# A two-layer decoder step on one core: two rotating buffers for the opening conditioning weights, the small loads on ScalarE's queue, and unread products on constants in three pauses of TensorE

## The chip, the cores and the metric

The kernel runs on one core of a Trainium2 chip. The metric is the device time of one execution in microseconds (us), the median over runs of the same program. A profile of one execution is there too; it has a time of its own.

## The reference, cut to what matters

One inference step of two decoder layers on 320 tokens: 256 of one prompt and 8 samples of 8 tokens. The width is 2048, all in float32. Each layer normalises its input, scales and shifts it by amounts that depend on the sequence, mixes, and adds the gated result back.

```
cond = silu(c)                                   # 9 sequences x 2048
for layer in range(2):
    mod = cond @ ada_w[layer] + ada_b[layer]     # 2048 x 6144 weights
    shift, scale, gate = split(mod, 3)
    h = rms_norm(x, norm_w[layer]) * (1 + scale) + shift
    if layer == 0:                               # attention heads beside gated recurrence
        out = even_mixer(h, ...)                 # w_in 2048 x 6656, w_out 2048 x 2048
    else:                                        # gated short convolution
        out = odd_mixer(h, ...)                  # w_in 2048 x 8192, w_out 2048 x 2048
    x = x + gate * out
return x, new key and value caches, recurrent states, convolution states
```

Before `h` of layer 0 can be made, its shift and its scale are needed, two thirds of the first `ada_w`.

## The kernel before, in words

**Layout.** Activations lie with channels in the 128 partitions and the 320 tokens in the free dimension: a tensor of width 2048 is 16 tiles of 128 x 320. Weights come in chunks of 512 x 256 numbers, 512 KB each: `raw` (four slots) for the projections. ScalarE rounds a chunk to `wh`, VectorE writes the rest, `wl = raw - wh`, and TensorE makes three products for each pair of tiles: high with high, high with low, low with high. One chunk is a "quarter": 24 products of 320 columns (`early_quarter`, L706 to L708; `unit`, L644 to L646).

**Conditioning.** `ada_w` is taken in groups G of 256 columns, four chunks each. A group is 16 products of 256 columns (`ada_chunk`, L684), which the trace shows as 32 instructions since a float32 product is issued as two. Then ScalarE copies the sum (`ada_evac`, L1172), `ada_select` (L718) turns it, and VectorE adds the bias (`mod_first`, L1603). Even G are shifts, odd G scales; groups 2j and 2j+1 serve pair j of the 16 tiles of `h`.

**The opening on TensorE.** It transposes the nine conditioning rows (L726), waits for `x` (`s_xin`) and transposes it in eight pairs of tiles, six transposes a pair (L744). ScalarE squares and copies each pair; TensorE may be two pairs ahead of it. Then come the transposes of the small vectors (L747, L748), group 0, the sum of squares (L734), `ada_select(0)`, the 16 transposes of the convolution state (L757), group 1, `ada_select(1)`. Now VectorE and ScalarE make `h` pair 0, while TensorE waits; then the first half of quarter 0, group 2, the first half of quarter 1, group 3, again a wait for `h` pair 1, and the second halves. From there on a loop over 32 quarters (`NE`) has groups 4 to 15 in between, by the table `ADA_AT`: group 4 in step 1, group 5 in step 2 ahead of quarter 2, groups 6 and 7 in halves over the next four steps, and so on.

**The loads.** SyncE issues nearly all loads from one queue, in program order, and stands where a load has to wait for its buffer. It issues the conditioning rows, `x`, the ten small loads (L364 to L372), groups 0 and 1, chunk `raw` 0, group 2 behind the wait for `s_tp` 3 (the small transposes have been made, since group 2's buffer lies where they read), then group by group with the `raw` chunks in between (`load_ada_chunk`, L390; `load_early`, L397). Group 1 and group 2 have buffers of their own (`ada1`, `ada2`), all other groups use `adaw`: from group 4 on, a chunk of group G waits until TensorE has used the same chunk of group G-1 (`ada_used`).

**The turn between the layers.** After the last output unit TensorE makes the sum of squares (L734) and two groups of conditioning (`ada_accumulate_gap`, L625), then waits for `h` of layer 1. VectorE and ScalarE make it in eight pairs (`modulate`, `low_part`, L1665). The first unit of the odd layer takes each pair as it comes.

Of the kernel before, what the change touches and what calls it, by code (L numbers as in the profile page):

```python
# [29 lines left out]
ALU = mybir.AluOpType  # L30
ACT = mybir.ActivationFunctionType
# [74 lines left out]
def hybrid_step_kernel(nc, a, o):  # L106
# [24 lines left out]
    adaw = sb("adaw", [P, 4, QK, UC])  # L131
# [8 lines left out]
    ident = sb("ident", [P, P])  # L140
# [217 lines left out]
    def _(sp):  # L358
# [2 lines left out]
        for t in range(2):  # L361
            sp.dma_start(xnat[:, t, :], a["x_prompt"][0, t * P:(t + 1) * P, :]).then_inc(s_xin, 16)
        sp.dma_start(xnat[0:NS, 2, :], a["x_sample"].rearrange("b j d -> (b j) d")).then_inc(s_xin, 16)
        sp.dma_start(vnat1[:, 0, :], a["ada_b"].rearrange("l (c p) -> (l c) p", p=P)).then_inc(s_vec, 16)  # L364
        sp.dma_start(vnat2[0:32, 0, :], a["norm_w"].rearrange("l (c p) -> (l c) p", p=P)).then_inc(s_vec, 16)
        sp.dma_start(vnat2[32:80, 0, :], a["odd_conv_w"].rearrange("l i (c p) -> (l i c) p", p=P)).then_inc(s_vec, 16)
        sp.dma_start(vnat2[80:88, 0, :], a["hgrn_lb_logits"].rearrange("l (c p) -> (l c) p", p=P)).then_inc(s_vec, 16)
        for n, name in ((0, "q_norm_w"), (1, "k_norm_w")):
            for half in range(2):
                sp.dma_start(vnat2[88 + n:89 + n, 0, 64 * half:64 * half + 64], a[name]).then_inc(s_vec, 16)  # L370
        sp.dma_start(vnat2[90:91, 0, :], a["hgrn_norm_w"]).then_inc(s_vec, 16)
        sp.dma_start(scnat[:, 0, :], a["state_conv"].rearrange("l b r d -> (l b r) d")).then_inc(s_scin, 16)  # L372

        def load_ada(G, col, layer):

            for s in range(4):
# [3 lines left out]
        def load_ada_chunk(cc):  # L380

            G, s = divmod(cc, 4)
            if G == 2:
                sp.wait_ge(s_tp, 3)
            if G == 3:
                sp.wait_ge(ada_used, s + 1)
            elif G > 3:
                sp.wait_ge(ada_used, 4 * (G - 1) + s + 1)
            buf, landed = (ada1[s][:], s_a1) if G == 1 else (ada2[s][:], s_a2) if G == 2 else (adaw[:, s], s_aq)
            sp.dma_start(buf, w_ada[0][:, QK * s:QK * s + QK, ds(ADA_COL[G] * UC, UC)]).then_inc(landed[s], 16)  # L390

        def load_early(n):
# [224 lines left out]
    def _(pe):  # L617
        mm, tr = nc.tensor.matmul, nc.tensor.transpose

        def ada_accumulate_gap(n):  # L620

            pe.wait_ge(s_ag[n], 64)
            for s in range(4):
                for j in range(4):
                    last = mm(bank[1 + 2 * n][32 * j:32 * j + 32, 0:UC], cond[:, QK * s + j, :], adaw_gap[n][:, s, j, :],  # L625
                              start=(s == 0), stop=(s == 3), skip_group_check=True)
                last.then_inc(ada_used, 1)
# [39 lines left out]
        def ada_accumulate(G, landed=None):  # L667
            pe.wait_ge(ada_out, G)
            for s in range(4):
                pe.wait_ge(s_aq[s], 16 * (G - 1) if landed is None else 16 * landed)  # L670
                for j in range(4):
                    last = mm(bank[0][32 * j:32 * j + 32, 0:UC], cond[:, QK * s + j, :], adaw[:, s, j, :],  # L672
                              start=(s == 0), stop=(s == 3), skip_group_check=True)
                last.then_inc(ada_used, 1)

        def ada_chunk(cc):

            G, s = divmod(cc, 4)
            if G and s == 0:
                pe.wait_ge(ada_out, G)  # L680
            buf = ada1[s] if G == 1 else ada2[s] if G == 2 else adaw[:, s]
            pe.wait_ge((s_a1 if G == 1 else s_a2 if G == 2 else s_aq)[s], 16 * (G - 1) if G > 2 else 16)
# [10 lines left out]
        def early_quarter(n, ks=range(QK)):  # L693

            u, kq = n % NA, n // NA
            if n >= 2:
                pe.wait_ge(bank_free[n % 2], n // 2)
            pe.wait_ge(lo_ready, n + 1)
            for m in range(2):
                out = pproj[:, 2 * (n % 2) + m, 0:T]  # L700
                cs = slice(m * P, m * P + P)
                for k in ks:
                    kk = QK * kq + k
                    if m == 0 and k % 2 == 0:
                        pe.wait_ge(h_ready, kk + 2)
                    mm(out, wh[:, n % 4, k, cs], hh[:, kk, :], start=(k == 0), stop=False)  # L706
                    mm(out, wh[:, n % 4, k, cs], hl[:, kk, :], start=False, stop=False)  # L707
                    last = mm(out, wl[:, n % 4, k, cs], hh[:, kk, :], start=False, stop=(k == QK - 1))  # L708
            if ks[-1] == QK - 1:
                last.then_inc(quarter_used, 1)  # L710

        def ada_select(G, ps=bank[1], first=False, rows=adas):
# [16 lines left out]
        def norm_sum(layer):  # L729
# [3 lines left out]
                pe.wait_ge(ss_done, KC)  # L733
            mm(bank[2][:, 0:T], ones[:], ssq, start=True, stop=True).then_inc(ss_sum, 1)  # L734

        pe.wait_ge(s_xin, 48)
        for j in range(KC // 2):
            if j >= 2:
# [7 lines left out]
        pe.wait_ge(s_vec, 16 * 9)  # L746
        tr(bank[1][:, 0:96], vnat1[:, 0, :], ident[0:96, 0:96])  # L747
        tr(bank[1][:, 96:96 + 91], vnat2[:, 0, :], ident[0:91, 0:91]).then_inc(s_tp, 1)  # L748
# [6 lines left out]
        pe.wait_ge(s_scin, 16)  # L755
        for c in range(KC):
            last = tr(bank[3][:, 16 * c:16 * c + 16], scnat[:, 0, c * P:c * P + P], ident[0:16, 0:16])  # L757
        last.then_inc(s_tp, 1)
# [320 lines left out]
        pe.wait_ge(mod_done, 40)  # L1079
        for n in range(2):  # L1080
            ada_accumulate_gap(n)

        def in1(i, ada):
            first = isinstance(i, int)
            if ada and not first:
                ada_accumulate(42 + i, i + 39)
# [12 lines left out]
            last.then_inc(e_cst, 1)  # L1099
# [31 lines left out]
    def _(act):  # L1131
# [36 lines left out]
        def ada_evac(G, first=False, out=adas, ps=bank[0]):  # L1168
# [2 lines left out]
                act.wait_ge(ada_sel, G)  # L1171
            A(out[:], ps[:, 0:UC], ACT.Copy).then_inc(ada_out, 1)  # L1172

        act.wait_ge(s_tp, 1)
        A(soft[:, 0:KC * NSEQ], bank[0][:, 0:KC * NSEQ], ACT.Sigmoid).then_inc(csig, 1)
        nc.scalar.preload_act_table_set("natural_log_exp_and_others")
        for j in range(KC // 2):
# [8 lines left out]
        act.wait_ge(s_tp, 2)  # L1186
        A(vecs[:, 0:187], bank[1][:, 0:187], ACT.Copy).then_inc(vecs_done, 1)
        act.wait_ge(lb_exp, 1)
        A(lb[:, 1, :], lb[:, 0, :], ACT.Exp).then_inc(lb_exp, 1)
        ada_evac(0, True)  # L1190

        def rsqrt(out, in_):
# [241 lines left out]
            A(hb, acts[:, ds(C_X1 + 2 * u, 2), :], ACT.Square).then_inc(h_sq, 1)  # L1434

        token_rsqrt(0)
        act.wait_ge(s_tp, 3)
        A(sct[:], bank[3][:, 0:256].rearrange("p (c r) -> p c r", c=KC), ACT.Copy).then_inc(s_tpe, 3)
        ada_evac(1)
        split_early(0)  # L1440
        modulate(0, 0, 0)
# [119 lines left out]
    def _(dve):  # L1561
# [50 lines left out]
        def seqs(ap):  # L1612
# [13 lines left out]
        dve.wait_ge(vecs_done, 1)  # L1626
        tt(lb[:, 0, :], lbl, lbl, ALU.subtract).then_inc(lb_exp, 1)

        def newton(y, m, t):

# [588 lines left out]
```

## Time and profile before

| | |
|---|---|
| median of 3 runs | 1397.62 us (1396.19 to 1398.78) |
| the profiled execution, its own time | 1399.48 us |
| its span, first to last instruction | 1397.8 us |
| TensorE busy | 1345.1 us, 96% of the span |
| mean granted TensorE clock | 0.982 |
| VectorE, ScalarE, GpSimd busy | 53%, 42%, 6% |
| moved by DMA | 281.56 MB, 201 GB/s on average |

Time outside the span is 1.7 us. TensorE's instructions are pipelined and their ends modelled, so the distance between two starts tells more than a duration. [...]

### The profile page before, as it was taken

To read this page: it belongs to the slowest core of one execution; us is meant where nothing else is said; L and a number is where in the kernel's file an instruction comes from. 1 tells how busy PE (TensorE), PEld (TensorE's weight loads), DVE (VectorE), ACT (ScalarE), POOL (GpSimd) and SP (SyncE) were. 2 spreads that over 40 slices of the span, in tenths; PEclk is the share of its full clock that TensorE was granted. 3 is DMA by queue.
4 is the path that set the end of the run, shared out by engine and by line. 5 is a ranking of instruction groups with operands and counts; after the bars stand their busy time and mean duration, and the time that the engine had idled before them with its cause. 6 is when DMAs were issued, how large, how long until landed. Compare 5 with 4: busy or idle time off the path is not lost.

```text
span 1397.8 us, 26490 instructions
## 1 busy us (share of the span) xinstructions
PE 1345.1 (96%) x10410; PEld 1240.5 (89%) x10410; DVE 745.0 (53%) x1496; ACT 586.3 (42%) x899; POOL 82.4 (6%) x161
## 2 busy tenths in 40 slices
PE   6689999999999999999999899999999999999997
PEld 3478788888888998989999799999999999999996
DVE  3234557755577877776544664534444444454441
ACT  4333336445565655566333443332333333333331
POOL 4000002000001110010000000000000000000011
PEclk9889999999999999999999999999999999999999
DMA  7799988555465767667779355646556454544451
GB/s 225 252 331 298 304 278 304 171 153 190 137 212 184 251 216 230 198 221 256 253 261 349 115 163 160 208 140 209 156 182 207 132 155 142 151 150 151 161 166 35
DMA packets 264165, 281.56 MB, mean 201 GB/s; under 512 B 9690, under 2 KB 260035, under 8 KB 263443
## 3 DMA queue, kind: packets, MB, share of 16 engines
q1 hardware_dynamic: 258332, 258.81, 58.7%
q0 software_dynamic: 5744, 21.51, 4.7%
q8 instruction: 63, 1.03, 0.3%
q14 instruction: 26, 0.21, 0.0%
HBM read 269.66 MB, written 12.47 MB: 202 GB/s over the span
## 4 chain that ended last, share of the span: by engine, by line
PE 90%; DVE 3%; DMA 3%; ACT 2%; issue 1%; SPq 0%; POOL 0%; ACTq 0%; DVEq 0%; POOLq 0%
PE pproj L644 15%; PE pproj L646 15%; PE pproj L645 15%; PE pproj L662 7%; PE pproj L664 7%; PE pproj L663 7%; PE bank L672 4%; PE pproj L706 3%; PE pproj L707 2%; PE pproj L708 2%; PE bank L684 2%; DMA adaw<-in_ada_w 2%; PE bank L718 1%; PE pproj L744 1%; PE bank L914 1%
## 5 line engine op out<-in xcount | busy, mean ns | idle before, releaser
L644 PE MATMUL pproj<-hh,wh 128*128 128x320 f32 x1216 | 378.8, 312 | 4.7 <-DVE hl L1665 4.7
L646 PE MATMUL pproj<-hh,wl 128*128 128x320 f32 x1216 | 376.8, 310 | 0.0
L645 PE MATMUL pproj<-hl,wh 128*128 128x320 f32 x1216 | 376.8, 310 | 0.0
L1569 DVE TENSOR_TENSOR wl<-raw,wh 128x1024 fp32r<-128x1024 f32 x180 | 219.7, 1225 | 277.0 <-ACT wh L1140 274.6
L1140 ACT ACTIVATE wh<-raw 128x1024 fp32r<-128x1024 f32 x180 | 190.3, 1058 | 344.9 <-PE pproj L646 337.7
L644 PEld LDWEIGHTS pproj<-hh,wh 128*128 128x128 f32 x1216 | 229.2, 189 | 10.1 <-issue 8.1
L645 PEld LDWEIGHTS pproj<-hl,wh 128*128 128x128 f32 x1216 | 229.3, 189 | 0.0
L646 PEld LDWEIGHTS pproj<-hh,wl 128*128 128x128 f32 x1216 | 229.2, 189 | 0.0
L662 PE MATMUL pproj<-hh,wh 128*128 128x320 f32 x640 | 207.7, 324 | 0.0
L663 PE MATMUL pproj<-hl,wh 128*128 128x320 f32 x640 | 199.5, 312 | 0.0
L664 PE MATMUL pproj<-hh,wl 128*128 128x320 f32 x640 | 199.4, 312 | 0.0
L1159 ACT ACTIVATE wh<-raw 128x1024 fp32r<-128x1024 f32 x116 | 122.2, 1056 | 158.1 <-PE pproj L664 128.9
L1586 DVE TENSOR_TENSOR wl<-raw,wh 128x1024 fp32r<-128x1024 f32 x116 | 141.6, 1221 | 75.2 <-ACT wh L1159 74.9
L662 PEld LDWEIGHTS pproj<-hh,wh 128*128 128x128 f32 x640 | 121.7, 190 | 19.5 <-issue 18.0
L663 PEld LDWEIGHTS pproj<-hl,wh 128*128 128x128 f32 x640 | 121.9, 190 | 0.5
L664 PEld LDWEIGHTS pproj<-hh,wl 128*128 128x128 f32 x640 | 121.8, 190 | 0.0
L706 PE MATMUL pproj<-hh,wh 128*128 128x320 f32 x256 | 86.0, 336 | 13.9 <-DVE hl L1665 6.9
L707 PE MATMUL pproj<-hl,wh 128*128 128x320 f32 x256 | 82.1, 321 | 0.0
L708 PE MATMUL pproj<-hh,wl 128*128 128x320 f32 x256 | 82.0, 320 | 0.0
L644 PE MATMUL pproj<-yh,wh 128*128 128x320 f32 x256 | 79.7, 311 | 0.0
L646 PE MATMUL pproj<-yh,wl 128*128 128x320 f32 x256 | 79.1, 309 | 0.0
L645 PE MATMUL pproj<-yl,wh 128*128 128x320 f32 x256 | 79.1, 309 | 0.0
(333 smaller groups left out, 1660.2 us busy)
## 6 DMA issues: line engine op xcount, KB each, us to landing
adaw<-in_ada_w SPq DMA_DIRECT2D x176, 512.0 KB, 7.2
raw<-in_odd_w_in SPq DMA_DIRECT2D x128, 512.0 KB, 3.7
raw<-in_even_w_in SPq DMA_DIRECT2D x104, 512.0 KB, 5.5
raw<-in_even_w_out SPq DMA_DIRECT2D x32, 512.0 KB, 6.1
raw<-in_odd_w_out SPq DMA_DIRECT2D x32, 512.0 KB, 3.3
ada<-in_ada_w SPq DMA_DIRECT2D x8, 512.0 KB, 8.6
s<-in_state_hgrn POOLq DMA_DIRECT2D x8, 512.0 KB, 6.1
out_sh_s<-s POOLq DMA_DIRECT2D x8, 512.0 KB, 4.4
```

The costliest lines, as they stand in the source:

```text
L644: mm(out, wh[:, q, k, cs], oph[:, kk, :], start=(kk == 0), stop=False)
L645: mm(out, wh[:, q, k, cs], opl[:, kk, :], start=False, stop=False)
L646: last = mm(out, wl[:, q, k, cs], oph[:, kk, :], start=False, stop=(kk == KC - 1))
L662: mm(out, wh[:, n % 4, k, cs], hh[:, kk, :], start=(kk == 0), stop=False)
L663: mm(out, wh[:, n % 4, k, cs], hl[:, kk, :], start=False, stop=False)
L664: last = mm(out, wl[:, n % 4, k, cs], hh[:, kk, :], start=False, stop=(kk == KC - 1))
L706: mm(out, wh[:, n % 4, k, cs], hh[:, kk, :], start=(k == 0), stop=False)
L707: mm(out, wh[:, n % 4, k, cs], hl[:, kk, :], start=False, stop=False)
L1140: A(wh[:, q], raw[:, q], ACT.Copy).then_inc(hi_ready, 1)
L1159: A(wh[:, n % 4], raw[:, n % 4], ACT.Copy).then_inc(hi_ready, 1)
L1569: tt(wl[:, q], raw[:, q], wh[:, q].bitcast(F32), ALU.subtract).then_inc(lo_ready, 1)
L1586: tt(wl[:, n % 4], raw[:, n % 4], wh[:, n % 4].bitcast(F32), ALU.subtract).then_inc(lo_ready, 1)
```

## The change

1. SyncE's ten small loads are issued by ScalarE as its first instructions.
2. TensorE makes the transposes of the small vectors and of the convolution state ahead of those of `x`, and ScalarE and VectorE do what follows from them there.
3. Between these and the transposes of `x`, ten products of the identity with itself, 128 columns, are put; nothing reads them.
4. From group 3 on, even groups go to `ada2`, odd ones to `adaw`. A chunk of group G waits for the same chunk of group G-2.
5. `keep_busy(n)`: n products of `ones` with `cond`, 512 columns each, into a bank that nobody reads then. Four stand after `ada_select(1)`, five at the turn, behind `ada_accumulate_gap`.

TensorE, the program's start, before (names are destination<-sources):

```order
2 L726 MATMUL bank<-ident,acts 128x9 x15
3 L744 MATMUL pproj<-ident,acts 128x128 [waits x_landed]
4 L744 MATMUL pproj<-ident,acts 128x128
5 L744 MATMUL pproj<-ident,acts 128x64
6 L744 MATMUL pproj<-ident,acts 128x128 x2
```

and after:

```order
2 L728 MATMUL bank<-ident,acts 128x9 x15
3 L739 MATMUL bank<-ident,acts 128x96 [waits vec_landed]
4 L740 MATMUL bank<-ident,acts 128x91
5 L743 MATMUL bank<-ident,acts 128x16 [waits sc_landed]
6 L743 MATMUL bank<-ident,acts 128x16 x15
7 L746 MATMUL bank<-ident 128x128 x10
8 L755 MATMUL pproj<-ident,acts 128x128 [waits x_landed]
```

The wait for `x` now stands behind two waits for small loads, 18 transposes and ten products.

SyncE's queue from the `raw` chunks 2 and 3 on, before; the fourth row is group 5:

```order
25 L397 DMA raw<-in_even_w_in 128x4x256 x2
26 L390 DMA adaw<-in_ada_w 128x4x256 [waits ada_used] x4
27 L397 DMA raw<-in_even_w_in 128x4x256 [waits lo_ready]
28 L390 DMA adaw<-in_ada_w 128x4x256 [waits ada_used] x4
29 L397 DMA raw<-in_even_w_in 128x4x256 [waits lo_ready]
```

and after, group 4 in the rows 18 to 21, group 5 in row 23:

```order
17 L387 DMA raw<-in_even_w_in 128x4x256 x2
18 L380 DMA ada_0_73<-in_ada_w 128x4x256 [waits ada_used]
19 L380 DMA ada_1_74<-in_ada_w 128x4x256 [waits ada_used]
20 L380 DMA ada_2_75<-in_ada_w 128x4x256 [waits ada_used]
21 L380 DMA ada_3_76<-in_ada_w 128x4x256 [waits ada_used]
22 L387 DMA raw<-in_even_w_in 128x4x256 [waits lo_ready]
23 L380 DMA adaw<-in_ada_w 128x4x256 [waits ada_used] x4
```

The order of the loads is the same. Group 4 goes to the other buffer, and each `ada_used` is waited for at a value lower by four.

```diff
@@ SyncE
-        sp.dma_start(vnat1[:, 0, :], a["ada_b"].rearrange("l (c p) -> (l c) p", p=P)).then_inc(s_vec, 16)
...
-        sp.dma_start(scnat[:, 0, :], a["state_conv"].rearrange("l b r d -> (l b r) d")).then_inc(s_scin, 16)
@@ load_ada_chunk
             if G == 2:
                 sp.wait_ge(s_tp, 3)
-            if G == 3:
+            elif G == 3:
                 sp.wait_ge(ada_used, s + 1)
             elif G > 3:
-                sp.wait_ge(ada_used, 4 * (G - 1) + s + 1)
+                sp.wait_ge(ada_used, 4 * (G - 2) + s + 1)
-            buf, landed = (ada1[s][:], s_a1) if G == 1 else (ada2[s][:], s_a2) if G == 2 else (adaw[:, s], s_aq)
+            buf, landed = (ada1[s][:], s_a1) if G == 1 else (ada2[s][:], s_a2) if G and G % 2 == 0 else (adaw[:, s], s_aq)
@@ TensorE
+        def keep_busy(n):
+            for _ in range(n):
+                mm(bank[2][:, 0:512], ones[:], cond[:].rearrange("p k s -> p (k s)"), start=True, stop=True)
...
+        pe.wait_ge(s_vec, 16 * 9)
+        tr(bank[1][:, 0:96], vnat1[:, 0, :], ident[0:96, 0:96])
+        tr(bank[1][:, 96:96 + 91], vnat2[:, 0, :], ident[0:91, 0:91]).then_inc(s_tp, 1)
+        pe.wait_ge(s_scin, 16)
+        for c in range(KC):
+            last = tr(bank[3][:, 16 * c:16 * c + 16], scnat[:, 0, c * P:c * P + P], ident[0:16, 0:16])
+        last.then_inc(s_tp, 1)
+        for _ in range(10):
+            mm(bank[2][:, 0:P], ident[:], ident[:], start=True, stop=True)
         pe.wait_ge(s_xin, 48)
...
         pe.wait_ge(xc_act, KC)
+        pe.wait_ge(ms_ready, 1)
+        keep_busy(4)
         early_quarter(0, range(0, 2))
...
         for n in range(2):
             ada_accumulate_gap(n)
+        pe.wait_ge(ms_ready, 2)
+        keep_busy(5)
@@ ScalarE
+        act.dma_start(vnat1[:, 0, :], a["ada_b"].rearrange("l (c p) -> (l c) p", p=P)).then_inc(s_vec, 16)
...
+        act.dma_start(scnat[:, 0, :], a["state_conv"].rearrange("l b r d -> (l b r) d")).then_inc(s_scin, 16)
```

## Rows read from the trace of the kernel before

**Rows 1.** The page: busy time, share of the span and instructions, TensorE's part first.
```profile
PE 1345.1 (96%) x10410; PEld 1240.5 (89%) x10410; DVE 745.0 (53%) x1496; ACT 586.3 (42%) x899; POOL 82.4 (6%) x161
```

**Rows 2.** Stages: stretch, length, busy us of each engine, granted clock, DMA share, GB/s.
```profile
13.00:27.70 14.70, 14.66 (x49) 7.48 (x49) 7.17 (x14) 9.10 (x14) 7.94 (x17) 1.00 1.07 322
...
36.40:41.70 5.30, 0.00 (x0) 0.00 (x0) 3.71 (x7) 2.05 (x4) 0.00 (x0) 0.88 0.99 335
41.70:56.10 14.40, 12.44 (x92) 9.03 (x92) 1.31 (x2) 1.44 (x2) 0.00 (x0) 0.69 0.76 241
56.10:61.50 5.40, 0.61 (x4) 0.53 (x5) 2.65 (x7) 3.25 (x6) 0.00 (x0) 0.95 0.99 329
61.50:69.50 8.00, 7.47 (x60) 6.25 (x60) 2.29 (x2) 2.56 (x4) 0.00 (x0) 0.82 0.44 142
69.50:78.40 8.90, 4.17 (x34) 0.83 (x33) 1.31 (x2) 0.92 (x2) 0.00 (x0) 0.59 1.05 348
78.40:83.40 5.00, 5.00 (x30) 5.00 (x26) 1.23 (x1) 1.44 (x2) 0.00 (x0) 0.70 1.10 354
```

**Rows 3.** Waits of TensorE from 0 to 140 us: total us, times, longest.
```profile
PE pproj L744 <- DMA acts<-in_x_sample: 6.9, 1, 6.9
...
PE bank L684 <- DMA adaw<-in_ada_w: 4.7, 4, 2.5
```

**Rows 4.** The same view from 160 to 200 us.
```profile
PE bank L684 <- DMA adaw<-in_ada_w: 1.4, 2, 0.8
```

**Rows 5.** The chain that ended last, opening: start us, us, what.
```profile
13.04 14.69 PE pproj L744 x48
27.73 0.35 PE bank L747
...
32.27 1.09 PE bank L757 x16
...
35.73 0.63 PE bank L718 x4
...
124.48 1.05 PE bank L778 x2
```

**Rows 6.** Timeline, TensorE and ScalarE: start us, us, instruction, [idle before <- releaser].
```profile
4.25 1.84 PE L726 MATMUL bank<-ident,acts 9*128 9x9 f32 x16 [4.25 <-DMA acts<-in_c_sample]
...
28.16 2.92 PE L684 MATMUL bank<-adaw,cond 128*32 128x256 f32 x32
...
33.29 1.93 PE L684 MATMUL bank<-ada,cond 128*32 128x256 f32 x32
...
42.69 0.47 PE L706 MATMUL pproj<-hh,wh 128*128 128x320 f32 x1
42.95 0.47 PE L707 MATMUL pproj<-hl,wh 128*128 128x320 f32 x1
...
64.93 0.31 PE L708 MATMUL pproj<-hh,wl 128*128 128x320 f32 x1
65.08 0.31 PE L706 MATMUL pproj<-hh,wh 128*128 128x320 f32 x1
```

**Rows 7.** DMA issues from 0 to 110 us: size, median us to landing.
```profile
adaw<-in_ada_w SPq DMA_DIRECT2D x30, 512.0 KB, 7.5
...
lmask<-lmask POOLq DMA_DIRECT2D x1, 112.0 KB, 5.9
```

**Rows 8.** SyncE's queue: start us, us until the last of them was issued.
```profile
6.73 0.32 SPq L372 DMA_DIRECT2D acts<-in_state_conv  x1
...
54.86 2.02 SPq L390 DMA_DIRECT2D adaw<-in_ada_w  x4
...
67.19 2.02 SPq L390 DMA_DIRECT2D adaw<-in_ada_w  x4
```

**Rows 9.** Timeline at the turn, VectorE's last part of `h` and TensorE's product.
```profile
808.54 0.82 DVE L1665 TENSOR_TENSOR hl<-soft,hh 128x640 fp32r<-128x640 f32 x1
...
809.41 0.41 PE L644 MATMUL pproj<-hh,wh 128*128 128x320 f32 x1 [0.17 <-DVE hl L1665]
```

More of the change, by code:

```diff
@@ L363, in _ @@
         sp.dma_start(xnat[0:NS, 2, :], a["x_sample"].rearrange("b j d -> (b j) d")).then_inc(s_xin, 16)
-        sp.dma_start(vnat1[:, 0, :], a["ada_b"].rearrange("l (c p) -> (l c) p", p=P)).then_inc(s_vec, 16)
[L365 to L371, printed above, removed]
-        sp.dma_start(scnat[:, 0, :], a["state_conv"].rearrange("l b r d -> (l b r) d")).then_inc(s_scin, 16)
         def load_ada(G, col, layer):
@@ L669, in ada_accumulate @@
             for s in range(4):
-                pe.wait_ge(s_aq[s], 16 * (G - 1) if landed is None else 16 * landed)
+                pe.wait_ge(s_aq[s], 16 * (G - 7) if landed is None else 16 * landed)
                 for j in range(4):
@@ L680, in ada_chunk @@
                 pe.wait_ge(ada_out, G)
-            buf = ada1[s] if G == 1 else ada2[s] if G == 2 else adaw[:, s]
-            pe.wait_ge((s_a1 if G == 1 else s_a2 if G == 2 else s_aq)[s], 16 * (G - 1) if G > 2 else 16)
+            if G == 1:
+                buf = ada1[s]
+                pe.wait_ge(s_a1[s], 16)
+            elif G and G % 2 == 0:
+                buf = ada2[s]
+                pe.wait_ge(s_a2[s], 8 * G)
+            else:
+                buf = adaw[:, s]
+                pe.wait_ge(s_aq[s], 8 * (G + 1) if G else 16)
             for j in range(4):
@@ L745, in _ @@
             last.then_inc(s_xt, 1)
-        pe.wait_ge(s_vec, 16 * 9)
-        tr(bank[1][:, 0:96], vnat1[:, 0, :], ident[0:96, 0:96])
-        tr(bank[1][:, 96:96 + 91], vnat2[:, 0, :], ident[0:91, 0:91]).then_inc(s_tp, 1)
         pe.wait_ge(cond_done, 1)
@@ L754, in _ @@
         ada_select(0, first=True)
[L755 to L758, printed above, removed]
         ada_first(1)
@@ L1085, in in1 @@
             if ada and not first:
-                ada_accumulate(42 + i, i + 39)
+                ada_accumulate(42 + i, i + 33)
             for k in range(4):
@@ L1172, in ada_evac @@
             A(out[:], ps[:, 0:UC], ACT.Copy).then_inc(ada_out, 1)
+        act.dma_start(vnat1[:, 0, :], a["ada_b"].rearrange("l (c p) -> (l c) p", p=P)).then_inc(s_vec, 16)
+        act.dma_start(vnat2[0:32, 0, :], a["norm_w"].rearrange("l (c p) -> (l c) p", p=P)).then_inc(s_vec, 16)
+        act.dma_start(vnat2[32:80, 0, :], a["odd_conv_w"].rearrange("l i (c p) -> (l i c) p", p=P)).then_inc(s_vec, 16)
+        act.dma_start(vnat2[80:88, 0, :], a["hgrn_lb_logits"].rearrange("l (c p) -> (l c) p", p=P)).then_inc(s_vec, 16)
+        for n, name in ((0, "q_norm_w"), (1, "k_norm_w")):
+            for half in range(2):
+                act.dma_start(vnat2[88 + n:89 + n, 0, 64 * half:64 * half + 64], a[name]).then_inc(s_vec, 16)
+        act.dma_start(vnat2[90:91, 0, :], a["hgrn_norm_w"]).then_inc(s_vec, 16)
+        act.dma_start(scnat[:, 0, :], a["state_conv"].rearrange("l b r d -> (l b r) d")).then_inc(s_scin, 16)
         act.wait_ge(s_tp, 1)
@@ L1176, in _ @@
         nc.scalar.preload_act_table_set("natural_log_exp_and_others")
+        act.wait_ge(s_tp, 2)
+        A(vecs[:, 0:187], bank[1][:, 0:187], ACT.Copy).then_inc(vecs_done, 1)
+        act.wait_ge(lb_exp, 1)
+        A(lb[:, 1, :], lb[:, 0, :], ACT.Exp).then_inc(lb_exp, 1)
+        act.wait_ge(s_tp, 3)
+        A(sct[:], bank[3][:, 0:256].rearrange("p (c r) -> p c r", c=KC), ACT.Copy).then_inc(s_tpe, 3)
         for j in range(KC // 2):
@@ L1185, in _ @@
             A(acts[:, C_X0 + 2 * j:C_X0 + 2 * j + 2, :], ps, ACT.Copy).then_inc(xc_act, 2)
[L1186 to L1189, printed above, removed]
         ada_evac(0, True)
@@ L1436, in _ @@
         token_rsqrt(0)
-        act.wait_ge(s_tp, 3)
-        A(sct[:], bank[3][:, 0:256].rearrange("p (c r) -> p c r", c=KC), ACT.Copy).then_inc(s_tpe, 3)
         ada_evac(1)
@@ L1618, in _ @@
            soft[:, 0:KC * NSEQ].rearrange("p (c s) -> p c s", c=KC), ALU.mult).then_inc(cond_done, 1)
+        dve.wait_ge(vecs_done, 1)
+        tt(lb[:, 0, :], lbl, lbl, ALU.subtract).then_inc(lb_exp, 1)
         V.memset(ssq, 0.0).then_inc(sqr, 1)
@@ L1625, in _ @@
                 tt(ssq, ssq, xsq[:, j % 2, e, :], ALU.add).then_inc(sqr, 1)
-        dve.wait_ge(vecs_done, 1)
-        tt(lb[:, 0, :], lbl, lbl, ALU.subtract).then_inc(lb_exp, 1)
         def newton(y, m, t):
```

## The prediction

> **What bounds the kernel now.** I read the busy times first: TensorE works 1345.1 us, 96% of the span [rows 1], so time can be won only where it stands or runs at the lower of its two clock levels. The stages show where [rows 2]. From 83 us on it is nearly always busy. Of the first 83 us, from 36.4 to 41.7 it does nothing, from 56.1 to 61.5 it works 0.61 us, and from 69.5 to 78.4 it works 4.17 of 8.90 us, with the DMA at a share of 1.05. Clock: 0.69 from 41.7 to 56.1, 0.59 from 69.5 to 78.4, 0.70 from 78.4 to 83.4. The waits name the causes: 6.9 us for the last load of `x`, 4.7 us in four pieces for chunks of `ada_w` [rows 3], and 1.4 us more for such chunks between 160 and 200 us [rows 4]. The chain that ended last runs through TensorE in the opening [rows 5], so what is won there moves everything behind it, as long as the loads keep up.
>
> The price of the lower level: within a quarter two products start 0.26 us apart at 42.7 and 0.15 us apart at 64.9 [rows 6]. A group of `ada_w` takes 2.92 us at the start and 1.93 us later [rows 6].
>
> **The second buffer (part 4).** SyncE issued group 5 from 67.19 to 69.21, as group 4's products freed `adaw` [rows 8]. A chunk takes 7.5 us to land [rows 7], so TensorE waited. With two buffers group 5's loads need group 3 used instead; group 4's issue at 54.86 shows when that was [rows 8]: 12.3 us earlier. By the other parts below TensorE is 2.3 us early here, so group 5 would be issued from 52.5 to 54.6 and land at 7.5 us more, by 62 (group 4, ahead of it, leaves already when group 2 is used), and TensorE wants it at 69.5 - 2.3 = 67. So the stage 69.50 to 78.40, 8.90 us, shrinks to a group at 1.93 us [rows 2, 6]: -7.0 us. Quarter 2 behind it, 5.00 us at a clock of 0.70 [rows 2], then begins at the upper level: 24 products, 0.15 us apart, 3.6 us: -1.4 us. Cover: if the chunks land more than 5 us later than that the wait comes back, one for one, up to 7.0. Further on, the 1.4 us [rows 4] have the same cause; I take 1.0, bounds 0 and 1.4. Sum -9.4 us.
>
> **ScalarE's queue and the order at the start (parts 1, 2).** On SyncE's queue the last small load is issued at 6.73, in 0.32 us [rows 8]. On ScalarE ten of that cost 3.2 us, done at about 4.3; its first activation waits anyway for the transposes of 4.25 to 6.1 [rows 6]. SyncE can issue groups 0 and 1 some 3.9 us earlier, which is worth nothing: they are used after `x`. Off TensorE's path behind `x` go L747 with its neighbour, about 0.5 us, and L757, 1.09 us [rows 5]: -1.6 us. They now stand ahead of `x`, which ended a wait at 13.04 [rows 5], and cost nothing if the small loads are early. The conditioning rows landed by 4.25 us from the start [rows 6], so a load takes at most that with free engines: 4.3 + 4.2 = 8.5 us. GpSimd's load among SyncE's traffic took 5.9 us [rows 7], which makes 10.2. I take 8.5. The two and 16 transposes then cost 0.5 + 1.84 us [rows 5, 6] and end at 10.8.
>
> **Ten products before `x` (part 3).** Twenty instructions of 128 columns. The nearest row is L747, 96 columns at the lower level, 0.35 us with its start [rows 5], so 7 us is the upper bound; the lower one comes from four instructions of L718 with full weights in 0.63 us [rows 5], 0.16 each, 3.2 us. Since the level should rise on the way, I take 5 us. They end at 15.8, 2.8 us behind the 13.04 of before; bounds 14.0 and 17.8, and 19.5 if the loads take 5.9. What would they bring? The transposes of `x` took 14.69 us [rows 5] for eight pairs; ScalarE's 14 activations there took 9.10 us [rows 2], so all 16 take 10.4, and transposes at the upper level could give 4.3 at most, with the handovers between the two engines some 3.5. But TensorE was busy for 14.66 of 14.70 us there, and the group right behind it still took 2.92 and not 1.93 us [rows 2, 6]: transposes alone did not raise the clock in 14.7 us. I expect the level to fall again within the first pairs, and take 0.5 us of the 3.5. This part: +2.3 us; with the 1.6 above, +0.7 us.
>
> [...]
>
> **Four products after group 1 (part 5).** `ada_select(1)` ended at 36.36 [rows 5]; 512 columns as two instructions took 1.05 us at the upper level (L778) [rows 5], so four take 4.2 us, to 40.6, inside the pause that ends at 41.7 [rows 2]. They cost nothing at the upper level; at the lower one 8.4 us, 3.1 too late. Ahead of them group 1 ran at the upper level (1.93 us) [rows 6], so the first holds. What they can save: 12 products of quarter 0 and 12 of quarter 1, 12 x 0.11 = 1.4 us each (0.26 less 0.15), and 1.0 us of group 2 between them. All three lay at the lower level in a stretch whose clock was 0.69 [rows 2, 6]. That is 3.8 us if the clock stays up through the pause of about 2 us between group 2 and quarter 1; I take 3.0, bounds 0 and 3.8.
>
> **Five products at the turn (part 5).** They cost about 5.2 us in a pause, and TensorE is not what is late there: at 809.41 it waits 0.17 us for the part of `h` that VectorE wrote from 808.54 on [rows 9]. So what the lower clock had cost it was already made up there, behind the pace of `h`, and a faster clock only makes it stand longer. 0 us, bounds -0.5 and +0.8.
>
> **Sum.** -9.4 + 0.7 - 3.0 + 0 = -11.7 us against the profiled execution, 1399.5 us, gives 1387.8. That execution is 1.9 us above the median of the three runs, 1397.6, so the median becomes 1385.9; I say 1386. Behind 83 us nothing else moves: the load order is the same, groups from 16 on use `adaw` as before.
>
> **Rivals.**
> A. *The clock holds through the transposes.* For it: ten products are the densest work that the start has. Against: the group at 2.92 us. It adds 3.0 us and group 0's 1.0: 1382.
> B. *The four products do not hold the clock*, because 2 us of pause remain behind them or behind group 2. For it: the levels alternate from 40 to 83 us on pauses of a few us [rows 2]. The 3.0 us are lost: 1389. If the products themselves fall to the lower level, 3.1 more: 1392.
> C. *The DMA becomes the bound.* Its share is 1.05 to 1.10 from 69.5 to 83.4 at some 350 GB/s [rows 2]. Up to group 5 and `raw` 5 there are 30 chunks, 15.7 MB, and 2.9 MB before them: 53 us at 350 GB/s, with 3.5 us of start 57; pauses in which SyncE waits for group 0 and group 2 to be used, as much as 8 us, make 65; at the 322 GB/s of the first stage [rows 2] it is 69.3, when TensorE wants it at 67. With 2.3 us there, the 1.0 booked behind it not won and as much again as [rows 4] shows, 4.7 us are gone: 1391. Against it: later 24 chunks need 36 us at 350 GB/s, and TensorE's eight quarters of 3.6 us with four groups of 1.93 us want 36.5 without a pause.
> D. *Slower: the small loads wait behind SyncE's big ones.* SyncE now fills the engines without a break from 3 us on: `x`, nine chunks, 7.3 MB, 21 us, until about 24.5. If ScalarE's loads were served last, they would land at 26.5, TensorE would begin with `x` at 26.5 + 2.3 + 5 = 33.8 and not 15.8, +18.0 us: 1404. It decides from a landing at 8.5 + 11.7 = 20.2 us on. Against it: GpSimd's small load, on another queue, landed in 5.9 us in the middle of such traffic, where a chunk on SyncE's own took 7.5 [rows 7].
>
> [...]
>
> **Chances.** The forecast as it stands 0.52 (its own range 1383 to 1389), A 0.13, B 0.16, C 0.13, D 0.06. The range 1379.5 to 1392 takes in A, B, C and the bounds of the ten products, and leaves out D and combinations. Two kernels of this length are told apart from 0.2%, 2.8 us, on: below 1394.8 is faster. Of D nearly all is slower, of B and C a little falls within 0.2%: faster 0.92, same 0.03, slower 0.05.
>
> **What the profile of the changed kernel would show.** No wait of more than 1 us for chunks of `ada_w` ahead of quarter 2, and quarter 2 ending near 73 us instead of 83.4, at a clock of 1.00. Small transposes at 8 to 11 us, ten products to 14 to 17, then `x` again with about 1.8 us a pair; with A it would be 1.4 to 1.5. Groups 2 and 3 at 1.93 us. At the turn the same distance from the sum of squares to the end of the first unit. The prediction is wrong if the transposes of `x` start later than 20 us, if group 5 still waits, or if what is won by 83 us is not there at the end.

## The result and the profile after

The changed kernel takes 1391.83 us, the kernel before 1396.47 us, medians of 20 runs each; the ratio is 0.9964, with a 95% interval of 0.9951 to 0.9976. Run again beside other kernels, 12 times, it took 1389.62 us against 1397.09, and the ratio was 0.9947 (0.9933 to 0.9961). That is 4.6 to 7.5 us, where the forecast was 11.7. The first profiled execution has 1389.18 us with a span of 1387.6, that of the repetition 1395.18 us with a span of 1393.6. So one pair of traces can overstate or understate the change by several microseconds, and what follows goes by stretches.

TensorE's waits up to 140 us, us in total, times, longest, answer to [rows 3]:

```profile
PE bank L739 <- DMA acts<-in_hgrn_norm_w: 7.9, 1, 7.9
PE pproj L703 <- DVE hl L1683: 4.3, 1, 4.3
...
PE bank L715 <- DVE mods L1621: 1.2, 1, 1.2
```

The wait for chunks of `ada_w` is gone, and so is the one for `x`. In its place TensorE waits for the last of the nine vector loads, and then 0.5 us for the convolution state. A wait of 1.2 us is new: `ada_select(1)` (L715) has to wait until VectorE has added the bias of group 0, which VectorE does behind the normalisation. So moving the state's 16 transposes out of there won less than their 1.09 us.

The timeline of TensorE in the opening, to be laid beside [rows 5, 6]:

```profile
13.83 0.42 PE L739 MATMUL bank<-ident,acts 96*128 96x96 f32 x1 [7.85 <-DMA acts<-in_hgrn_norm_w]
...
14.87 1.88 PE L743 MATMUL bank<-ident,acts 16*128 16x16 f32 x16 [0.47 <-DMA acts<-in_state_conv]
16.68 4.64 PE L746 MATMUL bank<-ident 128*128 128x128 f32 x20
21.11 2.88 PE L755 MATMUL pproj<-ident,acts 128*128 128x128 f32 x12
24.28 10.13 PE L755 MATMUL pproj<-ident,acts 128*128 128x128 f32 x36 [0.29 <-ACT acts L1209]
34.34 2.80 PE L681 MATMUL bank<-adaw,cond 128*32 128x256 f32 x32
...
41.41 0.58 PE L715 MATMUL bank<-sel,adas 128*128 128x9 f32 x4 [1.23 <-DVE mods L1621]
41.85 3.68 PE L722 MATMUL bank<-cond,ones 128*128 128x512 f32 x8
47.35 0.41 PE L703 MATMUL pproj<-hh,wh 128*128 128x320 f32 x1 [1.82 <-DVE wl L1604]
```

`x` starts at 21.11 and not at 13.04 us. From the first product on the identity to the first transpose of `x` 4.43 us pass for 20 instructions, 0.21 us apart nearly throughout; in x_first_15_again, below, the same products are 0.21 us apart at first and 0.11 from the middle on. So here the lower level held through all ten. The first six transposes of `x` still start 0.21 to 0.35 us apart, the next fifteen mostly 0.16 to 0.21, and then 0.27 to 0.35 again: the clock rose at 22.5 us and fell at 25.9, both inside `x`. Group 0 takes 2.80 us, nearly what it took before. The four products fit their pause.

The clock records of all thirteen traces have two values, 1.00 and 0.50. Products on the identity start 0.21 us apart at the lower and 0.11 at the upper (x_first_15_again), the instructions of 512 columns 0.85 and 0.43 (x_first_15). The first record is a rise, at 30.2 us in the kernel before and at 22.5 in the changed one. Ahead of it the views print 1.00, as in the first line of [rows 2], and that is no reading: the kernel before has 1.00 from 27.7 to 30.0 us too, yet its group 0 took 2.92 us and its group 1 1.93 [rows 6].

The same stretches as in [rows 2]; 73.3 to 77.0 is quarter 2:

```profile
42.00:47.30 5.30, 3.53 (x8) 1.26 (x8) 3.73 (x7) 2.77 (x4) 0.00 (x0) 1.00 0.89 301
47.30:57.70 10.40, 8.39 (x92) 5.92 (x92) 1.31 (x2) 0.38 (x1) 0.00 (x0) 1.00 0.63 206
57.70:63.00 5.30, 0.61 (x4) 0.52 (x4) 2.60 (x7) 3.21 (x6) 0.00 (x0) 0.72 1.09 353
63.00:70.40 7.40, 7.32 (x56) 6.17 (x56) 2.35 (x2) 1.60 (x2) 0.00 (x0) 0.74 0.56 174
70.40:73.30 2.90, 2.40 (x38) 1.46 (x36) 1.31 (x2) 1.92 (x3) 0.00 (x0) 1.00 0.99 330
73.30:77.00 3.70, 3.70 (x30) 3.68 (x26) 1.23 (x1) 1.33 (x2) 0.00 (x0) 1.00 1.04 341
```

The 8.90 us between group 4's selection and quarter 2 have become 2.90, quarter 2 takes 3.7 us at a clock of 1.00 instead of 5.00 at 0.70, and the stretch of the first half quarters takes 10.4 at 1.00 instead of 14.4 at 0.69. SyncE issued group 5 11 us earlier than in [rows 8]:

```profile
50.01 2.02 SPq L380 DMA_DIRECT2D ada<-in_ada_w  x4
...
56.41 4.20 SPq L380 DMA_DIRECT2D adaw<-in_ada_w  x4
```

### The profile page after: what moved, and what is told of

It reads as the page before. It is cut to its first block, busy times and chain, and to the rows that moved or that the text cites. A ratio compares the mean times of both kernels' runs of the same rounds, so it can differ in the third digit from the quotient of the medians.

```text
span 1387.6 us, 26567 instructions
## 1 busy us (share of the span) xinstructions
PE 1344.7 (97%) x10448; PEld 1240.2 (89%) x10448; DVE 744.2 (54%) x1496; ACT 585.1 (42%) x899; POOL 81.9 (6%) x161
## 4 chain that ended last, share of the span: by engine, by line
PE 93%; DVE 3%; ACT 2%; issue 1%; DMA 1%; ACTq 0%; POOL 0%; POOLq 0%; DVEq 0%
PE pproj L634 16%; PE pproj L636 15%; PE pproj L635 15%; PE pproj L652 7%; PE pproj L654 7%; PE pproj L653 7%; PE bank L662 4%; PE pproj L703 3%; PE pproj L705 2%; PE pproj L704 2%; PE bank L681 2%; PE bank L715 1%; PE bank L920 1%; PE pproj L755 1%; DMA acts<-in_state_conv 1%
```

## The experiments

Two theories at first. L: the small loads land late, and the start eats what the rest wins. C: the start costs what was forecast, and the gains behind it were sized too high. For each kernel the table gives, from its trace and in us, where the transposes of `x` start, and then three distances: from there to the start of `ada_select(1)`, from that to the third quarter (quarter 2 done), and from that to the sum of squares at the turn. The last column is the ratio of the times. The kernels were timed in four groups, each beside the kernel before, whose median was 1396.47, 1395.94, 1397.09 and 1396.88 us; the ratios can be compared across the groups, the medians only within one. Ratio and medians need not give the same difference, so both are named where it matters.

| kernel | `x` starts | to select 1 | to third quarter | to the turn | ratio to before (95%) |
|---|---|---|---|---|---|
| before | 13.04 | 22.7 | 49.1 | 704.6 | |
| changed | 21.11 | 20.3 | 37.0 | 700.8 | 0.9964 (0.9951 to 0.9976) |
| changed_again | 21.55 | 20.4 | 39.3 | 703.9 | 0.9947 (0.9933 to 0.9961) |
| two_buffers | 12.44 | 24.1 | 38.6 | 700.8 | 0.992 (0.9901 to 0.9939) |
| start_only | 21.33 | 20.3 | 48.6 | 702.2 | 1.0025 (1.0012 to 1.0038) |
| no_ten | 17.32 | 21.8 | 39.3 | 703.9 | 0.9937 (0.9916 to 0.9958) |
| small_first | 15.77 | 22.1 | 38.3 | 700.9 | 0.9941 (0.9918 to 0.9964) |
| no_four | 21.69 | 21.4 | 38.5 | 700.8 | 0.9951 (0.9933 to 0.9969) |
| no_five | 20.05 | 20.3 | 40.9 | 703.9 | 0.9961 (0.9947 to 0.9975) |
| x_first_15 | 12.64 | 21.3 | 37.0 | 700.8 | 0.989 (0.9871 to 0.9909) |
| x_first_15_again | 12.07 | 21.4 | 38.4 | 700.8 | 0.9903 (0.9888 to 0.9918) |
| no_four_15 | 12.70 | 22.1 | 38.0 | 700.8 | 0.9921 (0.9907 to 0.9934) |
| x_first_no_15 | 12.12 | 24.1 | 38.2 | 700.8 | 0.9917 (0.9903 to 0.993) |

From the sum of squares to the end of the span every kernel takes the same 608.4 us.

### Part 4 alone

```diff
-                sp.wait_ge(ada_used, 4 * (G - 1) + s + 1)
+                sp.wait_ge(ada_used, 4 * (G - 2) + s + 1)
...
```

> The kernel before with part 4 alone: groups of ada_w rotate between two buffers. Theory L (the small loads land late and the start eats what the rest wins): the second buffer is worth what the pair of traces shows for it, 7.0 us of waits, 1.4 us of clock behind them and about 1 us later, so 8 to 10 us faster than the kernel before, thus more than the whole change. Theory C (the start costs the 0.7 us forecast and the gains behind it were sized too high): 2 to 5 us faster. In the profile under both: no wait for chunks of ada_w ahead of quarter 2.

1386.08 us against 1395.94 us: 9.9 us by the medians, 11 by the ratio, more than the whole change. From select 1 to the third quarter it takes 38.6 us instead of 49.1. That stretch in full, first of before, then of this kernel:

```profile
35.70:84.80 49.10, 31.70 (x237) 22.95 (x237) 13.35 (x23) 13.07 (x19) 0.00 (x0) 0.76 0.86 280
```

```profile
36.50:75.20 38.70, 26.04 (x237) 20.26 (x237) 13.40 (x23) 13.05 (x19) 0.00 (x0) 0.82 1.08 341
```

The same 237 instructions. The DMA moved at 341 GB/s instead of 280: the buffer filled the pauses of the loads. Of the 10.4 us, 8.4 lie where the buffer can act: from group 4 to the third quarter it takes 9.9 us instead of 18.3. The other 2.1 lie ahead of group 4, where TensorE waits for no chunk in either trace and only the clock differs: from quarter 0 to its second half 17.4 us instead of 19.8, of which 0.3 is lost again up to group 4. Theory L is favoured, C is out for this part.

### Parts 1 to 3 alone

```diff
             elif G > 3:
-                sp.wait_ge(ada_used, 4 * (G - 2) + s + 1)
+                sp.wait_ge(ada_used, 4 * (G - 1) + s + 1)
...
-        keep_busy(4)
...
-        keep_busy(5)
```

> The kernel before with parts 1 to 3 alone: small loads on ScalarE's queue, their transposes ahead of those of x, ten products between; one buffer, no other products. Theory L: the transposes of x start at 21 instead of 13 us, about 1.5 us come back inside them and 1 us behind them, so 5 to 6 us slower than the kernel before. Theory C: within 1.5 us of it.

1400.83 us against 1395.94: 4.9 us slower by the medians, 3.5 by the ratio. `x` starts at 21.33, and `ada_select(1)` at 41.6 instead of 35.7. This is the part of the change that loses, shown by itself, and slower clear of noise, though by less than the 5 to 6 us that L gave for it; C is out.

### Without the ten products

```diff
-        for _ in range(10):
-            mm(bank[2][:, 0:P], ident[:], ident[:], start=True, stop=True)
```

> The changed kernel without the ten products on the identity. Theory L: the transposes of x start at 16.8 instead of 21.1 us, but all at the lower clock (14.7 instead of 13.2 us), so 2.5 to 4 us faster than the changed kernel, 7 to 9 us faster than the kernel before. Theory C, by which the start matters little: within 1 us of the changed kernel.

1388.42 us against 1395.94: 7.5 us faster than before, 8.8 by the ratio. In this trace:

```profile
15.50 1.88 PE L743 MATMUL bank<-ident,acts 16*128 16x16 f32 x16 [0.55 <-DMA acts<-in_state_conv]
17.32 14.69 PE L753 MATMUL pproj<-ident,acts 128*128 128x128 f32 x48
31.93 2.90 PE L681 MATMUL bank<-adaw,cond 128*32 128x256 f32 x32
```

The transposes of `x` are back at 14.69 us. From the state's transposes to `x` 1.8 us pass here and 6.2 in the changed kernel, so the ten products cost 4.4 us. Between the first and the last transpose of `x` 14.3 us pass here and 12.9 there, so they gave back 1.4: net 3.0. This kernel's interval overlaps those of both comparisons of the changed one, so the time alone doesn't show it; the traces do.

### The small loads ahead of x on SyncE's queue

```diff
+        sp.dma_start(vnat1[:, 0, :], a["ada_b"].rearrange("l (c p) -> (l c) p", p=P)).then_inc(s_vec, 16)
...
         for t in range(2):
             sp.dma_start(xnat[:, t, :], a["x_prompt"][0, t * P:(t + 1) * P, :]).then_inc(s_xin, 16)
...
-        act.dma_start(vnat1[:, 0, :], a["ada_b"].rearrange("l (c p) -> (l c) p", p=P)).then_inc(s_vec, 16)
...
```

> The changed kernel, but the ten small loads are issued by SyncE ahead of x instead of by ScalarE. Theory L, with the cause that they land late because on each DMA engine they take turns with x: now they land by 8 to 9 us, the small transposes and the ten products end at about 15 us, x is late by 2 to 4 us (issued 3.9 us later, landing 15 to 16.5), so the transposes of x start at 15 to 17 instead of 21.1 us and the kernel is 4 to 6 us faster than the changed one. Rival M: small loads take 9 us whoever issues them and whatever runs beside them (many descriptors, single partitions): they land at 12 to 13 us, and the kernel is within 2 us of the changed one.

The DMA issues, first of the changed kernel, then of this one, show size and us to landing:

```profile
acts<-in_x_sample SPq DMA_DIRECT2D x1, 512.0 KB, 12.0
acts<-in_state_conv ACTq DMA_DIRECT2D x1, 128.0 KB, 10.1
```

```profile
acts<-in_x_sample SPq DMA_DIRECT2D x1, 512.0 KB, 9.6
...
acts<-in_state_conv SPq DMA_DIRECT2D x1, 128.0 KB, 2.7
```

```profile
7.57 1.89 PE L752 MATMUL bank<-ident,acts 16*128 16x16 f32 x16 [1.10 <-DMA acts<-in_state_conv]
9.39 4.27 PE L755 MATMUL bank<-ident 128*128 128x128 f32 x20
15.77 14.20 PE L764 MATMUL pproj<-ident,acts 128*128 128x128 f32 x48 [2.11 <-DMA acts<-in_x_sample]
```

The state landed in 2.7 us with nothing big in front of it, and in 10.1 us beside `x`. M is out: the late landing comes from the company, not from the descriptors. That ScalarE's queue has a part in it is not excluded, since no run has ScalarE issue the loads with `x` out of the way; but on SyncE's own queue, behind `x`, the state took 8.1 us in the kernel before. Nor was ScalarE's queue held back altogether. From 8 to 12 us the changed kernel has packets and MB of both queues, q1 being SyncE's and q10, which the kernel before lacks there, ScalarE's:

```profile
q1 hardware_dynamic: 93, 0.63, 92.8%
q10 hardware_dynamic: 35, 0.12, 14.1%
```

`x` itself landed at 2.60 + 12.0 = 14.6 us beside the small loads, where the kernel before had it at 13.04. The time, 1387.33 against 1389.62 us of the changed kernel in the same comparison, moved 2.3 us by the medians and 0.8 by the ratios, less than the 4 to 6 expected. Of the 5.8 us by which `x` starts earlier, 1.7 were lost up to select 1, since the ten products had here lost most of their effect: the clock rose at 13.1 us and had fallen by 16.6, with the wait for `x` in between. The intervals don't separate the two.

### Without the four products

```diff
-        pe.wait_ge(ms_ready, 1)
-        keep_busy(4)
```

> The changed kernel without the four products after group 1. By the forecast (they keep the clock up through quarter 0, group 2 and quarter 1) 3 to 4 us slower than the changed kernel. Theory C, by which they mostly don't hold it: within 1.5 us.

1391.54 us, ratio 0.9951; the changed kernel beside it 1389.62, ratio 0.9947. That is 1.9 us by the medians and 0.6 by the ratios, with intervals that overlap: less than the forecast's 3 to 4, and C's 1.5 lies between the two. From select 1 to the third quarter it took 38.5 us without them, and with them 37.0 and 39.3 in two traces of the same kernel. The stages of the repetition:

```profile
47.90:53.90 6.00, 4.50 (x48) 3.22 (x48) 0.95 (x2) 0.38 (x1) 0.00 (x0) 1.00 0.36 115
53.90:64.00 10.10, 5.83 (x48) 4.56 (x48) 2.13 (x7) 2.32 (x5) 0.00 (x0) 0.83 1.00 333
64.00:71.00 7.00, 6.04 (x23) 6.07 (x24) 3.18 (x3) 2.48 (x3) 0.00 (x0) 0.51 0.53 175
```

The clock is held at 1.00 up to 53.9, through the first half of quarter 0 and group 2. The first half of quarter 1 comes behind a pause of 1.4 us, from 54.3 on, and there the level is the lower one. In the repetition two products of quarter 0 and two of quarter 1:

```profile
48.46 0.31 PE L703 MATMUL pproj<-hh,wh 128*128 128x320 f32 x1
48.60 0.30 PE L704 MATMUL pproj<-hl,wh 128*128 128x320 f32 x1
...
55.28 0.47 PE L703 MATMUL pproj<-hh,wh 128*128 128x320 f32 x1
55.55 0.47 PE L704 MATMUL pproj<-hl,wh 128*128 128x320 f32 x1
```

Without the four it is the other way round, quarter 0 at the lower level and quarter 1 at the upper:

```profile
50.01 0.47 PE L703 MATMUL pproj<-hh,wh 128*128 128x320 f32 x1
50.27 0.47 PE L704 MATMUL pproj<-hl,wh 128*128 128x320 f32 x1
...
57.63 0.31 PE L703 MATMUL pproj<-hh,wh 128*128 128x320 f32 x1
57.78 0.31 PE L704 MATMUL pproj<-hl,wh 128*128 128x320 f32 x1
```

All traces, us from the first to the last start of each piece (about 1.7, 1.55 and 1.7 when all of it is at the upper level):

| kernel | four products | quarter 0, first half | group 2 | quarter 1, first half |
|---|---|---|---|---|
| before, start_only | no | 3.1, 3.1 | 2.6, 2.7 | 3.1, 3.0 |
| two_buffers, no_four, no_four_15 | no | 3.1, 3.1, 3.0 | 1.7, 1.6, 1.55 | 1.7, 1.7, 1.7 |
| changed, x_first_15 | yes | 1.7, 1.7 | 1.55, 1.55 | 1.7, 1.7 |
| changed_again, no_ten | yes | 1.7, 1.7 | 1.55, 1.55 | 3.1, 3.1 |
| small_first, x_first_15_again, x_first_no_15 | yes | 1.7, 1.7, 1.7 | 1.55, 1.55, 1.55 | 2.7, 2.6, 2.8 |
| no_five | yes | 2.4 | 2.2 | 3.1 |

So with two buffers the four products win the 1.4 us of quarter 0 in seven of eight traces, and in six of eight lose 0.9 to 1.4 us in quarter 1. In three of them, the repetition among these, the 24 products behind the next pause, 4.3 us for `h` pair 1, also take 6.2 us, where the three kernels without the four have 4.8 to 5.0. The products move the lower clock to a later piece of work.

### Without the five products at the turn

```diff
-        pe.wait_ge(ms_ready, 2)
-        keep_busy(5)
```

> The changed kernel without the five products at the turn. By the forecast no difference: TensorE is behind the pace of h there in any case. The rival, that they matter there: 1 to 3 us slower, with a longer distance from the sum of squares to the end of the first odd unit.

1391.82 us, ratio 0.9961, beside 1389.62 and 0.9947. By the medians that is 2.2 us slower, inside the rival's range, but the intervals overlap, and the traces say that it does not come from the turn: the distance from the sum of squares to the start of the second odd unit is 26.9 us here, with the five products, and before. The stages, first of this kernel, then of the changed one:

```profile
785.20:793.10 7.90, 4.40 (x66) 2.29 (x67) 5.62 (x12) 3.75 (x7) 0.00 (x0) 1.00 0.00 0
793.10:819.00 25.90, 23.69 (x147) 22.68 (x148) 20.95 (x35) 18.92 (x29) 0.00 (x0) 0.93 0.34 102
```

```profile
779.20:787.50 8.30, 8.30 (x77) 4.10 (x77) 6.09 (x12) 4.21 (x8) 0.00 (x0) 1.00 0.00 0
787.50:813.00 25.50, 23.04 (x149) 21.54 (x148) 20.46 (x35) 18.45 (x29) 0.00 (x0) 1.00 0.33 105
```

The clock rises from 0.93 to 1.00 and nothing ends earlier. The first product of the odd layer even starts later with them, 8.3 us behind the sum of squares instead of 7.9, and that is made up as well. With 608.4 us to the end in all thirteen traces, the five products are worth nothing.

### The changed kernel again

No edit.

> The changed kernel once more, as what the three others are compared with: 3 to 7 us faster than the kernel before under every theory.

1389.62 us against 1397.09, 7.5 us by the medians, ratio 0.9947. Its trace is 6.0 us longer than the first: 0.5 us up to select 1, 2.3 up to the third quarter, 3.1 between that and the turn.

### x first, and 15 products in the idle stretch ahead of it

The kernel before with the second buffer, the four products, and this:

```diff
-    scnat = cols(28, 1, D, 2 * NB)
+    scnat = sb("scnat", [2 * NB, 1, D], F32, o_h)
...
-                sp.wait_ge(s_tp, 3)
+                sp.wait_ge(s_tp, 1)
...
+        for _ in range(15):
+            mm(bank[2][:, 0:P], ident[:], ident[:], start=True, stop=True)
         pe.wait_ge(s_xin, 48)
...
-        pe.wait_ge(s_scin, 16)
-        for c in range(KC):
-            last = tr(bank[3][:, 16 * c:16 * c + 16], scnat[:, 0, c * P:c * P + P], ident[0:16, 0:16])
-        last.then_inc(s_tp, 1)
         ada_first(1)
+        pe.wait_ge(s_scin, 16)
+        for c in range(KC):
+            last = tr(bank[3][:, 16 * c:16 * c + 16], scnat[:, 0, c * P:c * P + P], ident[0:16, 0:16])
+        last.then_inc(s_tp, 1)
         ada_select(1)
```

> The kernel before with the second buffer and the four products (as in the change), the small loads and their transposes behind x as before, the convolution state's transposes moved behind group 1, the state's landing place moved to memory that group 2 doesn't use (so SyncE needn't wait for its transposes), and 15 unread products on the identity placed ahead of every wait for a load, between 6 and 13 us. Theory L: x starts at 13 to 13.5 us, the transposes take 13 to 14.5 us, and nearly the whole forecast shows: 11 to 14 us faster than the kernel before. Theory C: 4 to 7 us faster.

1382.08 us against 1395.94: 13.9 us faster than before, 15.4 by the ratio. Products of the same kind, placed where TensorE has nothing else:

```profile
5.90 6.34 PE L749 MATMUL bank<-ident 128*128 128x128 f32 x30
12.64 2.37 PE L758 MATMUL pproj<-ident,acts 128*128 128x128 f32 x12 [0.40 <-DMA acts<-in_x_sample]
15.31 2.41 PE L758 MATMUL pproj<-ident,acts 128*128 128x128 f32 x12 [0.30 <-ACT acts L1201]
17.96 7.04 PE L758 MATMUL pproj<-ident,acts 128*128 128x128 f32 x24 [0.24 <-ACT acts L1201]
25.43 3.53 PE L691 MATMUL bank<-adaw,cond 128*32 128x256 f32 x32
```

More than half of `x` is transposed at the upper level, now with ScalarE as the one that is waited for, the rest and most of group 0 at the lower one. The transposes took less than the 13 to 14.5 us expected, 12.0 between the first start and the last.

Three last runs take this version apart. The first leaves its four products out:

```diff
-        pe.wait_ge(ms_ready, 1)
-        keep_busy(4)
```

> x_first_15 without the four products after group 1. Theory P (pooled from the traces so far: with the four products 37.0 to 40.9 us pass from ada_select(1) to the third quarter's start, 38.6 on average, without them 38.5 and 38.6): the four products buy nothing, since the clock they hold falls a pause later; within 1.5 us of x_first_15, and 38 to 39 us for that distance. The forecast's theory, that they are worth 3 us: 2 to 4 us slower, 40 us or more.

The second leaves the fifteen out and keeps the four:

```diff
-        for _ in range(15):
-            mm(bank[2][:, 0:P], ident[:], ident[:], start=True, stop=True)
```

> x_first_15 without the 15 products on the identity ahead of x. If products that stand in an idle stretch raise the clock for the first transposes: the transposes of x take 14.7 instead of 12 us, 2 to 3 us slower than x_first_15. If the trace's 12 us were chance of the clock: within 1 us.

The third is x_first_15 once more, with no edit.

> x_first_15 once more, as what the other two are compared with: 12 to 15 us faster than the kernel before.

Measured: 1382.58 us for x_first_15_again, 1385.31 without the 15, 1385.69 without the four, 1396.88 before. The 15 products are worth 2.7 us by the medians, 2.0 by the ratios, with intervals that overlap; the traces agree, with 14.3 us between the first and the last transpose without them, and 12.0, 11.4 and (in no_four_15) 12.7 with them. The four seem worth 3.1 us by these medians, 2.5 by the ratios, with intervals that overlap too. By time that is the forecast's 2 to 4 and outside P's 1.5; the distance to the third quarter, 38.0 us, is P's and not the forecast's 40 or more. The same distance is 37.0 and 38.4 with them. Of the 3.1, 1.3 us stand in the traces ahead of the place where the four would be. Whether they are worth nothing or some 2 us is left open.

## Why the prediction was wrong

The prediction named its own signs. One came true: the transposes of `x` start at 21.11 us, later than 20. Group 5 did not wait. Of the forecast's 11.7 us, 4.6 to 7.5 are there.

**The small loads and the order at the start**, the step that failed first: "a load takes at most that with free engines: 4.3 + 4.2 = 8.5 us", upper bound 10.2. TensorE's waits for them ended at 13.83 and 14.87 us. ScalarE had issued them by 5.0 us (6.1 in the repetition) and not by 4.3, which is the small part; the transfer was mis-sized by 5 to 6 us. The DMA engines were not free then: their share from 5 to 13 us is 1.01 in the changed kernel. The 5.9 us of GpSimd's load [rows 7] were taken as the price of a load beside big traffic, but that load was issued at 20.6 us, beside the chunks of weights; ScalarE's load of the state, beside `x` and the first chunks, took 10.1 (9.4 in the repetition). Rival D has the truth between its two ends: the small loads did not wait for everything of SyncE's, since they landed about when `x` did and not at 26.5, and so they put TensorE not 18.0 but 8.1 us behind. D was decided by all or nothing, and the half-way case stood in no sum.

**The ten products**, forecast at 5 us and bounds of 3.2 to 7: 4.4 measured. The size is right, the reason is not: the level was to rise on the way, but all ten ran at the lower one, and there they were cheaper than the bound taken from L747. Forecast to give back 0.5 of a possible 3.5 us, an estimate with one reading behind it, group 0's 2.92 us right after 14.66 us of transposes: 1.4. The level fell within `x`, as said. With the products also late, `x` started 8.1 and not 2.8 us late.

While transposes with no products ahead of them ran, the clock rose in no trace: in the four kernels of that kind the 48 transposes of `x` took 14.3 us from first to last start, and the rise came only 2.0 to 5.2 us behind the start of group 0; in all nine that have products there and reached the upper level, the clock fell again before the last transpose. In four of the nine it rose 0.4 to 1.6 us behind the first transpose, right after the ten products.

**Part 2's -1.6 us** became -1.0, since VectorE's work behind the normalisation now ends last ahead of select 1 (1.2 us of waiting). Together parts 1 to 3 stood at +0.7 us at select 1; the two traces have 41.4 and 42.0 instead of 35.7, +5.7 to +6.2. By time, start_only: +3.5 to +4.9. This is where most of the missing gain went.

**The second buffer**, forecast at -8.4 us up to quarter 2 and -1.0 later: right in place, mechanism and size. From group 4 to the third quarter the traces have 18.3 us before and 9.9 with it, 8.4 less. By itself it took 10.4 us off the stretch from select 1 to the third quarter. The other 2.1 us are the better clock of group 2 and quarter 1, ahead of every wait that the buffer removes. All three kernels with two buffers and without the four products have it, and neither of the two with one buffer; whether the buffer brings it or chance is open. Of the 1.0 us later, the waits for chunks at 170 us are gone; the rest can't be told from chance.

**The four products**, forecast at -3.0, the second step that failed. Its condition was that "the clock stays up through the pause of about 2 us between group 2 and quarter 1", and in six of the eight traces with the products it did not. That is the pause that rival B named. Besides, the 1.0 us of group 2 and the 1.4 of quarter 1 were read from the kernel before; in the kernels with two buffers both had come back without the four, so only the 1.4 us of quarter 0 were there to win. The 8.4 us at the lower level, behind rival B's 1392, are twice 4.2, an estimate; x_first_15 alone shows such instructions at that level, 0.85 us apart and not 0.43, and its four products took 5.38 us, where the other seven traces have 3.68. Against the 38.4 us that the kernels without the four take on average from select 1 to the third quarter, the first trace of the changed kernel has 1.4 less and the repetition 0.9 more; the average of the eight with them is 38.5. **The five products**: 0 forecast, 0 measured, and for the reason given.

**Sum as measured**, at the third quarter: the changed kernel is 6.4 us ahead of the one before in the first trace and 3.5 in the second. That is -10.4 for the second buffer and the clock beside it, +5.7 or +6.2 for the start, and -1.7 or +0.7 for what remains, the four products and the chance of the clock. The forecast for the same place was -8.4 + 0.7 - 3.0 = -10.7. That the time, 1391.83 us, still lies inside the stated range of 1379.5 to 1392 bears out nothing: the upper end was there for B, and the 5 us lost at the start had no place in it.

## What to carry to other kernels

An early wait for a small load, put ahead of a wait for a big one, is only free if the small load lands first, and beside a big transfer of another queue it didn't here: issue it ahead, or wait for it behind. Products that only keep the clock up belong in a stretch where the engine has nothing else to do: fifteen there shortened the transposes behind them by 1.6 to 3.0 us, while ten on the path cost 4.4 us and gave back 1.4. Ahead of a further pause no gain from them is shown, and behind a slower engine's pace they buy nothing. That they would buy more directly ahead of long work that holds the clock itself is a guess that no run tried. Read what such products can win from a kernel that already has the other changes, since the pauses at which the clock falls move with them. Before a gain of a few microseconds is read from one pair of traces, take a second trace of the same kernel and see which stretches repeat.

## What the runs showed of the hardware that was not expected

A 128 KB load took 2.7 us to land ahead of `x`, 7.2 to 8.2 behind it on one queue, and 9.1 to 10.1 beside it on another. `x` lost time as well: its last load landed 11.4 to 13.2 us after its issue beside them, and 9.4 to 10.4 in the kernels where they came behind it. Being on another hardware queue did not get the small load past the big one, though both queues moved data at the same time. Whether the size of the packets of `x` or the number of small loads has a part in it was not tried.

The clock falls at different times in executions of the same program, at 60.0 us in the first trace of the changed kernel and at 53.9 in the repetition. Between 280 and 300 us, in the attention stage, the first trace of the changed kernel has these rows:

```profile
280.00:290.00 10.00, 10.00 (x55) 8.93 (x54) 5.05 (x18) 3.56 (x10) 0.00 (x0) 0.83 0.18 55
290.00:300.00 10.00, 10.00 (x64) 8.43 (x63) 5.18 (x18) 4.55 (x9) 1.86 (x2) 1.00 0.57 161
```

and the repetition these:

```profile
280.00:290.00 10.00, 10.00 (x53) 8.61 (x52) 6.20 (x21) 4.19 (x12) 0.00 (x0) 0.80 0.19 55
290.00:300.00 10.00, 10.00 (x44) 8.48 (x43) 3.68 (x16) 2.06 (x3) 1.86 (x2) 0.67 0.30 82
```

From the third quarter to the turn the thirteen traces take 700.8 or 700.9 us eight times, 703.9 three times, 702.2 (start_only) and 704.6 (before) once each; nothing that was edited lies there but the loads up to 190 us. Of the 6.0 us between the two traces of the changed kernel, 3.1 are of this kind.
